# Three PSUM banks in turn for the dense chunks, two for the small stages

**Profile.** The page is one execution under the profiler, slowest core; times in us unless marked ns, Lnnn a source line. Parts: engine busy times, 40 slices in busy tenths (PEclk is TensorE's granted clock), DMA queues, the critical chain, the costliest instruction groups (busy, mean ns, idle before and its releaser), DMA issues.

```text
span 2586.6 us, 55967 instructions; the slowest of 8 cores (2547.5 to 2586.6 us)
## 1 busy us (share of the span) xinstructions
PE 1994.5 (77%) x22208; PEld 986.0 (38%) x22208; DVE 1179.3 (46%) x1934; ACT 974.5 (38%) x1639; POOL 414.6 (16%) x686
## 2 busy tenths in 40 slices
PE   3788874796877986667878678857987997898892
PEld 2344431343333443323434234424443453344341
DVE  1445543353353634344433446455445564544432
ACT  3434443231444321355412435264244455422420
POOL 1312122000222100212100211121011212200210
PEclk9999988898999998888989889878999998999996
DMA  8886778767546576544657743232335321335243
GB/s 192 195 196 113 154 144 165 139 156 192 170 130 158 153 156 199 147 126 171 158 146 173 191 150 111 92 117 94 129 128 175 144 104 74 118 137 189 102 147 130
DMA packets 45327, 379.32 MB, mean 147 GB/s; under 512 B 5136, under 2 KB 5392, under 8 KB 22160
## 3 DMA queue, kind: packets, MB, share of 16 engines
q1 hardware_dynamic: 39024, 298.42, 33.5%
q0 software_dynamic: 6048, 77.34, 19.5%
HBM read 413.75 MB, written 91.23 MB: 195 GB/s over the span
## 4 chain that ended last, share of the span: by engine, by line
PE 44%; DMA 19%; ACT 12%; issue 11%; DVE 11%; POOL 2%; SPq 0%; DVEq 0%; ACTq 0%; POOLq 0%
PE dense L554 20%; PE dense L549 11%; PE solve L574 6%; DMA sb_xr<-x 6%; DMA sb_pw<-post_norm_w 4%; DMA sb_xt<-x 3%; DMA sb_wbuf<-wsc_in 3%; PE comm L574 2%; DMA sb_xt<-x_scratch 2%; ACT sb_xn L760 1%; DVE sb_xr L1180 1%; PE dense L551 1%; DMA sb_xr<-x_scratch 1%; DVE sb_tp L1005 1%; DVE sb_PR L1032 1%
## 5 line engine op out<-in xcount | busy, mean ns | idle before, releaser
L554 PE MATMUL dense<-sb_hT,sb_wbuf 128*128 128x512 bf16 (+1 forms) x4464 | 1096.2, 395 | 89.8 <-DMA sb_wbuf<-wsc_in 20.5
L554 PEld LDWEIGHTS dense<-sb_hT,sb_wbuf 128*128 128x128 bf16 x4464 | 420.1, 102 | 595.8 <-issue 214.1
L549 PE MATMUL dense<-sb_wbuf,sb_yT 128*128 128x512 bf16 x1536 | 381.5, 399 | 30.5 <-ACT sb_aob L837 21.3
L549 PEld LDWEIGHTS dense<-sb_wbuf,sb_yT 128*128 128x128 bf16 x1536 | 143.8, 101 | 201.5 <-issue 61.5
L1043 DVE TENSOR_TENSOR sb_TT<-solve,sb_TT 128x512 bf16<-128x512 f32 x160 | 110.0, 687 | 172.1 <-PE solve L574 172.0
L837 ACT ACTIVATE sb_aob<-dense 128x512 bf16<-128x512 f32 x96 | 57.3, 597 | 325.9 <-DVE sb_hT L994 325.9
L1032 DVE TENSOR_TENSOR sb_PR<-solve,sb_cb 128x512 bf16<-128x512 f32 x256 | 163.2, 680 | 26.1 <-PE solve L574 25.5
L994 DVE TENSOR_TENSOR sb_hT<-dense,sb_pw 128x512 bf16<-128x512 f32 x96 | 66.3, 690 | 226.8 <-PE dense L549 161.0
L1291 POOL TENSOR_TENSOR sb_Hf<-sb_hs,sb_sC 128x256 f32<-128x256 f32 x64 | 43.1, 673 | 673.1 <-DVE sb_hs L1057 673.1
L881 ACT CAST sb_PR<-solve 128x512 bf16<-128x512 f32 x128 | 74.9, 585 | 168.1 <-PE solve L574 167.9
L574 PE MATMUL solve<-sb_PR 64*64 64x64 bf16 x4608 | 107.1, 197 | 38.6 <-issue 24.0
(11 more groups left out here) (175 smaller groups left out, 2973.5 us busy)
## 6 DMA issues: line engine op xcount, KB each, us to landing
sb_wbuf<-wsc_in SPq DMA_DIRECT2D x41, 2048.0 KB, 9.1
sb_wbuf<-wsc_in SPq DMA_DIRECT2D x35, 1536.0 KB, 8.1
sb_wbuf<-wsc_out SPq DMA_DIRECT2D x24, 2048.0 KB, 9.0
wsc_in<-w_in_p POOLq DMA_DIRECT2D x13, 2048.0 KB, 23.7
sb_wbuf<-w_in_p POOLq DMA_DIRECT2D x8, 2048.0 KB, 17.5
wsc_out<-w_out_p POOLq DMA_DIRECT2D x8, 2048.0 KB, 21.2
sb_xr<-x SPq DMA_DIRECT2D x32, 512.0 KB, 7.8
x_scratch<-sb_xr SPq DMA_DIRECT2D x32, 512.0 KB, 4.2
```

What stands on the lines that cost most here:

```text
L549: mm = e.matmul(P[:, :], lhsT=yT[:, k, c * 128:(c + 1) * 128], rhs=wt[:, k, :], start=s_, stop=t_)
L554: mm = e.matmul(P[:, 0:m], lhsT=wt[:, k, c * 128:(c + 1) * 128], rhs=hh[:, k, 512 - m:512], start=s_, stop=t_)
```

**Old kernel.**

| | before |
|---|---|
| time, median of 2 runs | 2597.7 us |
| time of the profiled execution | 2588.46 us |
| its span (slowest core) | 2586.6 us |
| spans of the 8 cores | 2547.5 to 2586.6 us |
| TensorE (PE) busy | 1994.5 us, 77% |
| VectorE (DVE) busy | 1179.3 us, 46% |
| ScalarE (ACT) busy | 974.5 us, 38% |
| GpSimd (POOL) busy | 414.6 us, 16% |
| granted TensorE clock, mean of a core | 0.904 to 0.914 |

**Task.**

```python
def hybrid_layer(x, ...):                        # two layers, D_MODEL 2048
    h = rms_norm(x, pre_w)
    proj = h @ w_in                              # 2048 x 6016: dense
    za, zb, zc, zd, gate = jnp.split(proj, SPLITS, axis=-1)
    ya = rwkv7_mixer(token_shift(za, mu), ...)   # delta-rule state, 8 heads of 64
    yb = swa_sink_attention(zb, sinks)           # window 128, blocks of 128
    yc = pool_mixer(zc, pool_w, pool_scale)
    yd = spatial_gating(zd, sgu_norm_w, sgu_w, sgu_b)
    y = jnp.concatenate([ya, yb, yc, yd], axis=-1) * jax.nn.silu(gate)
    return x + rms_norm(y @ w_out, post_w)       # 2048 x 2048: dense
```

**Patch.** The number of `comm` banks `NR` goes from three to two, and the bank that comes free becomes a third `dense` bank. The chunks take three banks in turn, and a chunk waits for the one three before it. `take` and `common` follow `NR`: a small stage waits for the holding two before it. The order in `SCHED` and all arithmetic are unchanged.

```diff
-NR = 3
+NR = 2
...
-    DB = [stack.enter_context(nc.psum_tensor("dense%d" % i, [128, 512], F32)) for i in range(2)]
+    DB = [stack.enter_context(nc.psum_tensor("dense%d" % i, [128, 512], F32)) for i in range(3)]
     SB = [stack.enter_context(nc.psum_tensor("solve%d" % i, [128, 512], F32)) for i in range(3)]
     CBK = [stack.enter_context(nc.psum_tensor("comm%d" % i, [128, 512], F32)) for i in range(NR)]
...
     def dbank(u, g, c):
-        return DB[CKI[u, g, c] % 2]
+        return DB[CKI[u, g, c] % 3]
...
         if h == 0:
-            q.wait_ge(a_ck, ("free", kk - 2))
-            q.wait_ge(v_ck, ("free", kk - 2))
+            q.wait_ge(a_ck, ("free", kk - 3))
+            q.wait_ge(v_ck, ("free", kk - 3))
```

**Predicted.** The prediction took TensorE, with gaps from waits in its one ordered list, to bound the kernel. It summed 2597.7 - 16 (dense waits) + 29 (attention) + 5 (other waits) = 2616 us and predicted 2615 us, range 2570 to 2660 us.

**Outcome.** Run time went up by 2.8%.

With three dense banks and two `comm` banks the kernel takes 2655.62 us (median of 11 runs, 2644.06 to 2675.78) against 2588.46 us for the kernel before (10 runs, 2570.12 to 2654.64). The ratio is 1.0284, 95% interval 1.0246 to 1.0323: some 73 us slower. On some executions, whatever the kernel, the cores of one die run slower at a lower granted clock; ratios and means over several executions leave these out, medians and spreads of times do not. The profiled execution, the fastest of the eleven, took 2644.06 us against 2588.46. The mean span of its eight cores is 2616.0 us against 2562.4 (+54 us) and the mean granted clock 0.899 against 0.910.

The account below looks back on a forecast made before the run.

Parts of the forecast that it names:

- Step 1: Dense chunks' waits for evictions: the third dense bank takes off 33 us, half is given back, 16 us gained.
- gross term: Dense chunks' eviction waits: at most about 3.5 us off each, 33 us in all.
- net term: What stays of the 33 us taken off dense chunks' waits: 16 us gained.
- half given back: Half of the 33 us is lost again as TensorE comes earlier to results not there yet.
- Step 2: Small stages: each of 24 attention tiles exposes one pair of exponentials, 1.2 us, so 29 us; other waits 5 us.
- 5 us for the rest: Other small-stage waits, such as for transposed input ahead of the scores, grow by perhaps 5 us.
- Step 3: The sum for the whole kernel: 2597.7 - 16 + 29 + 5 = 2616 us.

**Why the prediction missed: the direction held, the size did not.**

The prediction was 2615 us, 0.7% slower, with 0.75 on a change within 2% and 0.17 on more. Measured were 2655.62 us and 2.8%. The time lies inside the range of 2570 to 2660 us, near its upper end, but the change is four times the one forecast.

**The main cause**: the small stages need their third PSUM bank, and two thirds of the loss arise because a pair of attention scores takes two banks at once. With the ring cut from three banks to two and nothing else changed, the kernel took 1.0259 times as long (1.0178 to 1.0339); the full change gave 1.0284. With the ring cut and the second bank of each attention pair supplied from outside it, the ratio was 1.0084 (1.0034 to 1.0134). The same spare bank given to group norm or to the transposes left 1.0223 and 1.0245; by the mean span of the eight cores, attention's bank gave back 49 of the 67 us that the short ring costs and these two 19 and 17, with a standard error of some 7.

**Step 1, "33 us in all", of which 16 us stay gained.** This is the sum over the waits of dense chunks for an eviction, each cut by at most the time of a chunk. The gross term was too small: with a ring of two in both kernels, a third dense bank takes 44 us from those waits on the mean of the cores (117.0 to 73.2 us). The net term was too large: those two kernels take 2663.63 and 2661.63 us, so "half given back" should have been all of it, or nearly. One way back was foreseen: TensorE came earlier to the squares ahead of the key norm, and waited 112 us there in place of 91. The solve's waits, up by 20 us, had not been counted. And the 14.7 us wait of a dense chunk for the pooling input, counted as 3.5 us to be saved, was not there to be had: it came from a load that held ScalarE, and VectorE behind it, and with a ring of two the pooling product, one entry earlier in the same list, waits for VectorE first, 14.1 us. That wait moves even where the dense chunks keep two banks.

**Step 2, the attention pair, "1.2 us per tile, 29 us", and 5 us for the rest.** This is the step that failed most: 34 us were counted for the small stages, and their waits rose by 80, from 314 to 394 us on the mean of the cores. The stage was right, the mechanism and the size were not. I reckoned with the second pair of scores waiting for the exponentials of the first, in all 24 tiles. That did not come: the scores' waits for exponentials fell from 3.1 us to nothing. By the order of the list the second pair needs both banks of the first in only 6 of the 24 tiles, and one of them in 9; in the others transposes, group norm or state steps have taken banks in between. What came were two others. First, a stage that takes two banks out of two needs the whole ring empty, so the scores now wait for whatever ran last: for group norm or pooling 0 us before and 31 after, and in all 24 and 35. Second, once they are in, nobody else has a bank: the transposes wait 23.7 us for the exponentials (0 before). With a bank of its own for the second score of each pair, the scores wait 18.6 us in all and the transposes 0 for exponentials.

The rest of the +80 does not hang on that second bank but on a ring of two as such, and the sum had 5 us for all of it: the pooling product waits 17.7 us for the attention output (0 before, 17.6 with the pair's second bank outside the ring), and the first step of the recurrence's preparation, which takes two banks at once as well, 19.2 us for its banks (3.2 before, 19.1). The Trainium skill, page "Perfetto Trace Analysis", section "Optimization Strategy", says that a gap that keeps repeating on the engine that should be saturated can mean that PSUM has no room for the next tile; the trace agrees: on the slowest core the transposes' wait for the exponentials' bank comes 15 times, none over 3.0 us.

**Step 3, waits only.** The sum had no term for the clock. Of the 54 us on the mean of the cores, 29 are waits and 17 are matmuls that run slower, at a mean granted clock of 0.899 for 0.910. Behind one wait of 3.96 us, 8 matmuls took 3.62 us for 1.89.

**The step that held**: TensorE bounds the kernel through its waits in one ordered list, and shortening the ring makes those longer. In every kernel run here the time goes with the sum of its waits: 536 and 538 us for the kernel before and the one with attention's second bank outside the ring (both profiled near 2588 us), 565 to 585 us for all others (2633 to 2671 us).

**What stays open**: the kernel with that spare bank is still 0.8% slower than before. Its profiled execution took 2587.36 us, where its median is 2609.49, and so does not show that remainder: its small stages wait 38 us longer than with three banks for all, its dense chunks and its solve 36 us less. The largest rises stand ahead of the pooling product (+19) and the first step of the preparation (+16), and no run gave those a bank.

**What to carry to other kernels.**

Count a ring of banks by the largest claim, not by the number of users: where one stage takes two at once, a ring of two is a ring of one for it, and every stage beside it must finish first. A bank for that second claim alone brought two thirds of the loss back. Before you price a wait that a buffer removes, look at the entries next to it in the list of the same engine: if one of them needs the engine that is late, the wait only changes its place. The Trainium skill, page "Perfetto Trace Analysis", section "Matmul Optimizations", asks that all eight PSUM banks be in use; here seven banks and eight gave the same time (2663.63 and 2661.63 us) as long as the short ring stayed short, so it is where the eighth bank goes that counts.

**What the runs showed of the hardware.**

More waiting came with slower matmuls: the mean granted clock of the cores fell from 0.910 to 0.899, and the same 22208 matmuls took 17 us longer, more than half of the 29 us that the waits themselves added. Where TensorE had been busy without a gap the granted clock was 1.00 and 8 matmuls of 128x512 took 1.89 us; right behind a wait of 3.96 us it was 0.50, and they took 3.62 us. The kernel before shows the same behind its own waits, so only the sums over a core tell what the change costs in clock.
